# Down-projection weights: the low part formed by an accumulating transfer onto the negated high part

**Trace summary.** One profiled execution on the slowest core, in us unless ns is written; L12 is line 12 of the kernel. 1 busy time (PEld: TensorE's weight loads), 2 busy tenths in 40 slices (PEclk: granted clock), 3 DMA queues, 4 the chain that ended last, 5 costly groups with the idle time before them and its releaser, 6 DMA issues.

```text
span 968.6 us, 18808 instructions
## 1 busy us (share of the span) xinstructions
PE 952.3 (98%) x7513; PEld 866.9 (89%) x7513; DVE 603.2 (62%) x1087; ACT 434.7 (45%) x683; POOL 503.9 (52%) x361
## 2 busy tenths in 40 slices
PE   6999999999999999999999999999999999999998
PEld 5799899977888899999987999999999999888886
DVE  6508359963575769434937998777777778903002
ACT  5244165523766564342404465555555556511110
POOL 1386723323332317772724378888888885433331
PEclk9999999999999999999999999999999999999999
DMA  9896222126011133888641313222222222322331
GB/s 335 270 157 97 78 76 55 58 77 185 23 30 38 45 86 100 265 251 296 236 152 44 88 45 87 88 86 84 82 83 82 83 83 72 121 81 82 105 107 55
DMA packets 127826, 108.20 MB, mean 112 GB/s; under 512 B 8342, under 2 KB 104571, under 8 KB 127483
## 3 DMA queue, kind: packets, MB, share of 16 engines
q1 hardware_dynamic: 122728, 99.81, 34.1%
q0 software_dynamic: 1696, 3.25, 2.3%
q10 hardware_dynamic: 3315, 3.94, 1.1%
HBM read 101.45 MB, written 4.47 MB: 109 GB/s over the span
## 4 chain that ended last, share of the span: by engine, by line
PE 87%; DVE 5%; SPq 2%; issue 2%; POOL 1%; ACT 1%; DMA 1%; DVEq 0%; POOLq 0%; ACTq 0%
PE PA L1649 6%; PE PA L1647 6%; PE PA L1648 6%; PE PJ L923 6%; PE PJ L928 5%; PE PJ L924 5%; PE PA L1533 3%; PE PA L1535 3%; PE PA L1534 3%; PE PJ L1533 3%; PE PJ L1535 3%; PE PJ L1534 3%; PE PJ L1441 2%; PE PA L1367 2%; PE PJ L1442 2%
## 5 line engine op out<-in xcount | busy, mean ns | idle before, releaser
L713 POOL TENSOR_TENSOR wlo<-wraw,whi 128x1024 fp32r<-128x1024 f32 x53 | 133.1, 2513 | 257.4 <-ACT whi L1704 167.4
L923 PE MATMUL PJ<-h_hi,whi 128*128 128x320 f32 x336 | 104.8, 320 | 0.1
L924 PE MATMUL PJ<-h_lo,whi 128*128 128x320 f32 x336 | 101.1, 309 | 0.0
L928 PE MATMUL PJ<-h_hi,wlo 128*128 128x320 f32 x336 | 76.5, 309 | 0.0
L1704 ACT ACTIVATE whi<-wraw 128x1024 fp32r<-128x1024 f32 x39 | 41.0, 1052 | 71.8 <-PE PJ L928 23.2
L923 PEld LDWEIGHTS PJ<-h_hi,whi 128*128 128x128 f32 x336 | 63.0, 188 | 5.8 <-issue 3.6
L2220 ACT ACTIVATE whi<-wraw 128x1024 fp32r<-128x1024 f32 x21 | 22.3, 1060 | 98.6 <-PE PA L1535 51.6
L924 PEld LDWEIGHTS PJ<-h_lo,whi 128*128 128x128 f32 x336 | 63.1, 188 | 0.0
L880 POOL TENSOR_TENSOR behind<-behind_val,behind 128x512 fp32r<-128x512 f32 x40 | 52.0, 1301 | 19.0 <-ACT behind L2199 19.0
L1649 PE MATMUL PA<-h_hi,behind 128*128 128x320 f32 x192 | 59.3, 309 | 0.0
L928 PEld LDWEIGHTS PJ<-h_hi,wlo 128*128 128x128 f32 x336 | 56.1, 188 | 0.0
(11 more groups left out here) (593 smaller groups left out, 3234.3 us busy)
## 6 DMA issues: line engine op xcount, KB each, us to landing
wraw<-in_w_in_dram SPq DMA_DIRECT2D x72, 256.0 KB, 3.2
ada_rest<-in_w_ada_dram SPq DMA_DIRECT2D x32, 512.0 KB, 6.1
wraw<-in_w_up_dram SPq DMA_DIRECT2D x48, 256.0 KB, 3.8
wraw<-in_w_down_dram SPq DMA_DIRECT2D x42, 256.0 KB, 3.0
raw_even<-in_w_up_dram SPq DMA_DIRECT2D x40, 256.0 KB, 3.6
ada<-in_w_ada_dram SPq DMA_DIRECT2D x16, 512.0 KB, 7.5
out_dram<-x ACTq DMA_DIRECT2D x10, 256.0 KB, 2.1
x_rows<-in_x_sample_dram SPq DMA_DIRECT2D x2, 1024.0 KB, 6.5
```

The costliest lines, as they stand in the source:

```text
L713: pool.tensor_tensor(wlo[:, slot, 0:k, :], wraw[:, slot, 0:k, :], whi[:, slot, 0:k, :].bitcast(F32), ALU.subtract).then_inc(lo_done, done)
L923: pe.matmul(out, whi[:, slot, w0 + k, :], hi(k)[:, tok], start=start and k == k0, stop=False)
L924: pe.matmul(out, whi[:, slot, w0 + k, :], lo(k)[:, tok], start=False, stop=False)
L928: mm = pe.matmul(out, wlo[:, slot, w0 + k, :], hi(k)[:, tok], start=False, stop=stop and k == k1 - 1)
```

**Old kernel.**

| what | us |
|---|---|
| time, median of 2 runs | 970.21 (970.2 to 970.22) |
| span of the profiled execution | 968.6 |
| TensorE matmul busy | 952.3 (98%) |
| VectorE busy | 603.2 (62%) |
| GpSimd busy | 503.9 (52%) |
| ScalarE busy | 434.7 (45%) |

**Computes.**

```python
def conv_ffn(h, w_up, w_conv, b_conv, w_down):
    u = h @ w_up
    ch = u.shape[-1]
    u = lax.conv_general_dilated(u, w_conv[:, None, :], ...) + b_conv
    a, g = jnp.split(u, 2, axis=-1)
    return (a * jax.nn.silu(g)) @ w_down      # (640 x 2816) @ (2816 x 1024)
...
    x = x + gt2 * conv_ffn(h2, w_up, w_conv, b_conv, w_down)
```

**Patch.** For chunks 1 to 21 ScalarE makes two writes: `whi`, as before, and then `wlo` = -`whi`. GpSimd no longer subtracts; it issues two accumulating transfers of 256 KB for each chunk, which read the raw chunk from HBM a second time and add it onto `wlo`. TensorE waits for these transfers (two semaphores, one for each slot, which are past uses of earlier loads). SyncE loads a slot of `wraw` again once ScalarE has read it. Chunk 0 is as it was.

```diff
+LOW_BASE = [16 * 10, 16 * (ROWS + GC)]
...
+        low_in = [past_in, rpb_in]
...
             for n in range(1, N_DOWN):
                 if n < 3:
                     sp.wait_ge(lo_done, C_WIN + LOWS["A12", NF - 1])
-                wide_chunk(L_DOWN + n, n, w_dn_v, n >= 3, n % 2 ^ 1)
+                if n >= 3:
+                    sp.wait_ge(hi_done, H_DOWN + 2 * n - 4)
+                wide_chunk(None, n, w_dn_v, False, n % 2 ^ 1)
...
                 else:
-                    lo(n % 2 ^ 1, H_DOWN + n + 1)
+                    pool.wait_ge(hi_done, H_DOWN + 2 * n + 1)
+                    c, q = n // 11, n % 11
+                    for k in range(2):
+                        pool.dma_start(wide(wlo[:, n % 2 ^ 1, :, :])[:, k, :], w_dn_v[:, 2 * q + k, c * 512:(c + 1) * 512],
+                                       accum_op=ALU.add).then_inc(low_in[n % 2], 16)
...
             for n in range(N_DOWN):
                 c, q = n // 11, n % 11
-                pe.wait_ge(lo_done, L_DOWN + n + 1)
+                if n:
+                    pe.wait_ge(low_in[n % 2], LOW_BASE[n % 2] + 32 * ((n + 1) // 2))
+                else:
+                    pe.wait_ge(lo_done, L_DOWN + n + 1)
...
                 act.activation(whi[:, slot, :, :], wraw[:, slot, :, :], ACT.Copy).then_inc(hi_done, 1)
+                act.wait_ge(hi_done, H_DOWN + 2 * n)
+                act.activation(wlo[:, slot, :, :], whi[:, slot, :, :].bitcast(F32), ACT.Copy, scale=-1.0).then_inc(hi_done, 1)
```

**Predicted.** The prediction took TensorE to bound the down-projection; 970 us plus 18 us (about 10 stalls of 1.8 us over chunks 3 to 21) and about 1.5 us at chunk 1 gave about 990 us, 8 in 10 between 971 and 1022.

**After the run.** The changed kernel takes 1009.52 us (1009.37 to 1009.68), 39.3 us more than the 970.21 us before: a ratio of 1.04, 95% interval 1.037 to 1.043. The profiled execution's span is 1007.9 us, 39.3 us more than 968.6.

A forecast was written before the change was run, and what follows sets the result against it.

The forecast's parts named there:

- the removed subtraction: Down-projection, GpSimd: its 2.40 us lay in the shadow of the matmuls, so removing it gives nothing back.
- the refill would be longer than the matmuls cover: Down-projection weight slots: refill about 8.6 us after the change, 1.8 more than the 6.80 us of matmuls cover.
- The pair of transfers: GpSimd's two accumulating transfers per chunk: 6.3 us, with the 1.9 us that go with the bytes doubled to 3.8.
- The stalls: Down-projection, chunks 3 to 21: every second chunk stalls, about 10 stalls of 1.8 us, 18 us.
- the second reading of the weights: Down-projection, HBM traffic: reading the weights a second time is small beside a DMA share of 0.24.
- Chunk 1: Start of the down-projection: about 1.5 us of stall, as its slot comes free only as the up-projection ends.

**Why the prediction was right in its direction and range, and short by half.**

The main cause, shown: the change made the refill of a weight slot (high part, negation, two accumulating transfers) 8.8 us long in the median where the old one (high part, subtraction) took about 3.6 us, and with two slots only one chunk of matmuls, 6.80 us, covers it. The matmuls' starts show 28.3 us of gaps in all, and 11.1 us more in distances above full speed, 9.6 of them in matmuls at half clock behind such gaps; together 39.4 us, the 39.3 that were lost. With a third slot, and transfers as they were, the time was 978.8 us, against 1009.5 with two. With slow subtractions in place of the transfers, which made the refill 9.1 us long at most of the chunks that stalled and 10.0 to 11.3 at four, it was 1014.5 us. The delay in a two-slot loop is enough, the traffic isn't needed.

Point by point. The forecast was 990 us with a range of 971 to 1022; measured 1009.5.

- That the removed subtraction gives nothing back, as it lay under the matmuls: held. TensorE was busy for 20.00 of 20 us before, and nothing in the changed kernel's down-projection is faster.
- That the refill would be longer than the matmuls cover and every second chunk would stall: held. The chunks' ends stood 6.8 to 7.2 and 8.7 to 11.2 us apart in turn (835.90, 842.70, 853.47, 860.27 us at chunks 1 to 4) until chunk 15, after which the turn shifted.
- The pair of transfers, estimated at 6.3 us by doubling the part of a plain transfer that grows with its bytes: held. It measured 6.1 to 7.1 us at chunks 3 to 21, with a median of 6.3, but for chunk 16. With plain transfers in place of the accumulating ones the median was 4.7 us, 1.6 less, where 1.9 had been added for the destination. In the window of 145 us from 845 us the accumulating queue's 4896 packets took 41.1% of 16 engines, 0.195 us each; with plain transfers 4840 packets took 26.3% of 16 engines over 120 us, 0.104 us each, and GpSimd's issue took 0.54 in place of 1.06 us. The Trainium skill, "Collectives: The Full Stack", section on the bandwidth ceiling, says of a ReduceScatter that its add costs through two source reads, two read descriptors for a chunk where a copy has one. The trace agrees in that a packet with an add took 0.195 us and one without 0.104; that two reads are behind it no run here shows.
- The stalls, put at ten of 1.8 us, 18 in all: mis-sized, 23.5 us. Nine regular ones took 2.2 us on average, as the refill was 8.8 us in the median and up to 9.5, against 8.6 (the hand-overs alone took 0.36 us in place of 0.2). One of 3.1 us at chunk 16 comes while the output stores of the first half are under way and the pair takes 9.1 us, and one of 0.6 us comes at the last chunk.
- That the second reading of the weights is small: for the regular chunks the DMA engines had room for it, as with a third slot they stood 6.80 us apart again. But the DMA share went from 0.24 to 0.57 and more, and beside other traffic the pair took 9.5 us at chunk 2 and 9.1 at chunk 16.
- Chunk 1, put at 1.5 us: mis-sized, 4.9 us. It was assumed that its refill starts as the up-projection ends (814.1 us). ScalarE began it at 817.2 us, behind a convolution step that had waited 3.4 us for VectorE. That wait was in the trace before as well, and cost nothing there because the old refill was short.
- The missing term: TensorE's clock. The sum let each stall cost its own length. In fact the granted clock fell to between 0.83 and 0.92 in several 20 us stretches, and behind five of the waits 8 to 14 matmuls followed each other at about 0.43 us in place of 0.23, which is 9.6 us; with single slow ones elsewhere it is 11.1 us. That the fall comes with the pauses was shown from two sides: with the waits filled by unused matmuls the clock stayed at 1.00 from 820 to 940 us under the same transfers, and with slow subtractions in place of the transfers it fell as before. Not every pause brings it: with plain transfers the clock of the profiled execution stayed at 1.00 beside waits of up to 3.5 us. The Trainium skill, "TensorE: Matmul & The Clock Gate", Part 1, tells of a gate that halves the array's clock when it is idle; the trace agrees behind five of the waits, with 0.43 against 0.23 us, and shows no fall behind the others.

The sum as it should have been: 23.5 + 4.9 + 11.1 = 39.5 us, against 19.5 forecast.

Of the 39.3 us, 22.9 go with the accumulation itself: with plain transfers from the same queue, the rest left alone, the kernel took 986.6 us, and most of the half-clock matmuls went with the shorter waits. The other 16.4 stay even with plain ones. Negation, issue and landing still make a refill of 7.4 us in the median where a chunk stalled, and chunks 1, 2 and 16 alone waited 3.5, 1.7 and 3.1 us.

**What to carry to other kernels.**

Work taken off an engine that isn't the limit gives nothing back; what counts is the time from a slot's release to its refill, against the consumer's time for the slots that are still full (one chunk with two slots, two with three). A refill that moves to the DMA queue must be priced by issue and landing, with an accumulating transfer, here, near twice a plain one in engine time (0.195 against 0.104 us for a packet), and where it is too long, a third slot hides most of it: here 978.8 us in place of 1009.5, still above the 970.2 before the change. When TensorE begins to pause, allow for half-clock matmuls behind the pauses as well as for the pauses themselves; here they were 9.6 us beside 28.3 us of pauses.

**What the runs showed of the hardware that was not expected.**

Five of the waits were followed by 8 to 14 matmuls at or near 1.2 GHz, the others were not: from 920 to 960 us the clock stood at 1.00, though the starts of matmuls lie 2.0, 2.0 and 3.3 us apart there. With slow subtractions in place of the transfers, chunks 3, 5, 7 and 9 waited 2.5 to 3.6 us each and half-clock matmuls followed, while from chunk 12 on every chunk waited 1.2 us and the clock stood at 1.00. What tells the waits apart the runs do not show.

GpSimd's two issues for one chunk take 1.78 us when accumulating and 1.05 to 1.07 when plain, so even the issue of the transfers costs more; it lies within the refill.
